# V first in each pair of heads, and scale and shift behind the experts applied to the turned x

**Profiler page.** One profiled execution on the slowest core, in us unless ns is written; L12 is line 12 of the kernel. 1 busy time (PEld: TensorE's weight loads), 2 busy tenths in 40 slices (PEclk: granted clock), 3 DMA queues, 4 the chain that ended last, 5 costly groups with the idle time before them and its releaser, 6 DMA issues. The chain is left out here.

```text
span 6142.3 us, 97277 instructions
## 1 busy us (share of the span) xinstructions
PE 5043.7 (82%) x40497; PEld 2668.7 (43%) x40497; DVE 2275.0 (37%) x3749; ACT 1155.7 (19%) x2032; POOL 456.3 (7%) x397
## 2 busy tenths in 40 slices
PE   6787848995997765799498989999499998966788
PEld 3444422233356632232243449999444443322243
DVE  1333430003305643000462666666632641433331
ACT  0222200011211220000141222222211112412111
POOL 0000000001010000000121000000000332211100
PEclk8898969996998877899799989999799999988999
DMA  3101157664134434766332342323420223568621
GB/s 134 49 30 43 72 202 268 232 220 134 54 111 132 147 117 171 270 241 233 131 94 75 102 127 64 76 63 76 156 82 25 71 80 112 198 238 282 241 84 50
DMA packets 570004, 811.74 MB, mean 132 GB/s; under 512 B 174688, under 2 KB 321504, under 8 KB 569000
## 3 DMA queue, kind: packets, MB, share of 16 engines
q1 hardware_dynamic: 505688, 639.70, 31.6%
q0 software_dynamic: 26240, 95.43, 4.4%
q10 hardware_dynamic: 37712, 71.35, 3.2%
HBM read 1367.83 MB, written 199.82 MB: 255 GB/s over the span
## 5 line engine op out<-in xcount | busy, mean ns | idle before, releaser
L644 PE MATMUL na_acc<-xT,na_w 128*128 128x512 f32 x448 | 227.3, 657 | 99.0 <-DMA na_w<-in_na_w_in 90.1
L158 PE MATMUL ri_acc<-xT,ri_w 128*128 128x512 f32 (+1 forms) x576 | 255.0, 602 | 11.3 <-DMA ri_w<-in_even_w_in 11.3
L882 PE MATMUL op_acc<-op_w,op_m 128*128 128x512 f32 x512 | 224.5, 595 | 0.0
L158 PE MATMUL mi_acc<-xT,mi_w 128*96 128x512 f32 (+1 forms) x512 | 223.1, 596 | 0.0
L4162 PE MATMUL le_gp<-le_g,xT 128*128 128x512 f32 x512 | 220.9, 593 | 0.0
L777 DVE SCALAR_TENSOR_TENSOR na_e<-na_s,na_bs 128x256 f32<-128x256 f32 (+1 forms) x96 | 47.1, 491 | 381.7 <-PE na_t L670 327.3
L158 PEld LDWEIGHTS ri_acc<-xT,ri_w 128*128 128x128 f32 (+1 forms) x576 | 109.4, 191 | 156.6 <-issue 145.1
L644 PEld LDWEIGHTS na_acc<-xT,na_w 128*128 128x128 f32 x448 | 89.5, 209 | 201.0 <-issue 107.0
L213 PE MATMUL hi_acc<-hi_T,hi_S 128*128 128x512 f32 x384 | 170.1, 593 | 0.0
L1426 PE MATMUL moe1e_u_ps<-moe1w_wu,moe1e_xb 128*32 128x512 f32 x1280 | 147.2, 613 | 24.4 <-DMA moe1w_wu<-in_exp_w_up 14.9
L1426 PE MATMUL moe0e_u_ps<-moe0w_wu,moe0e_xb 128*32 128x512 f32 x1280 | 146.8, 612 | 20.5 <-DMA moe0w_wu<-in_exp_w_up 11.4
(11 more groups left out here) (729 smaller groups left out, 9390.7 us busy)
## 6 DMA issues: line engine op xcount, KB each, us to landing
x_tm<-in_exp_w_gate SPq DMA_DIRECT2D x80, 2048.0 KB
xT<-in_exp_w_gate SPq DMA_DIRECT2D x80, 2048.0 KB
moe0w_wu<-in_exp_w_up SPq DMA_DIRECT2D x80, 2048.0 KB
moe0e_wd<-in_exp_w_down SPq DMA_DIRECT2D x80, 2048.0 KB
moe1w_wu<-in_exp_w_up SPq DMA_DIRECT2D x80, 2048.0 KB
moe1e_wd<-in_exp_w_down SPq DMA_DIRECT2D x80, 2048.0 KB
scratch_rk_f<-ri_out POOLq DMA_DIRECT2D x8, 2048.0 KB, 7.0
sc_rx<-scratch_rk_f SPq DMA_DIRECT2D x32, 512.0 KB, 4.8
```

Of the source, the lines that this page charges most:

```text
L158: mm = pe.matmul(self.acc[i % 2][0:n, h * BANK:(h + 1) * BANK], self.wbuf[i % 3][:, k, 0:n], self.rhs[:, k, h * BANK:(h + 1) * BANK], star ...
L644: mm = pe.matmul(acc[:, h * BANK:(h + 1) * BANK], wt[:, u, :], xT[:, u, h * BANK:(h + 1) * BANK], start=(u == 0), stop=(u == KD - 1))
L882: mm = pe.matmul(acc[:, n % AHEAD, h * BANK:(h + 1) * BANK], m[:, k, n * P:(n + 1) * P], wb[k][:, h * BANK:(h + 1) * BANK], start=(k == 0) ...
```

**Timings so far.**

| what | value |
|---|---|
| time, median of 3 runs | 6148.16 us (6140.32 to 6148.86) |
| profiled execution: time, span | 6144.08 us, 6142.3 us |
| mean granted TensorE clock | 0.902 |
| busy: PE, DVE, ACT, POOL | 82%, 37%, 19%, 7% |
| attention stage | 40 to 640 us |
| highest rate in one of the 40 slices | 282 GB/s |

**Computes.**

```python
def na_mixer(x, w_in, rpb, mem_k, mem_v):
    h = x @ w_in
    q, k, v, q_mem = jnp.split(h, [NA_W, 2 * NA_W, 3 * NA_W], axis=-1)
    y = neighbourhood_attention(q * NA_DH ** -0.5, k, v, rpb)   # 12 heads of 64, 8 x 16 windows
    return jnp.concatenate([y, memory_attention(q_mem, mem_k, mem_v)], axis=-1)

# in each of the first two layers
x = layer_norm(ALPHA * x + mixed @ w_out[i], ln_g[i, 0], ln_b[i, 0])
x = layer_norm(ALPHA * x + moe(x, ...), ln_g[i, 1], ln_b[i, 1])
```

**Modification.**

- Attention: the tiles of a pair come in the order V, Q, K. `shift_v` waits for the first of them, the scores for the third.
- `add_and_norm`: no scale and shift of `x_tm`. ScalarE applies both when it copies the turned block out of PSUM, by eight activations with a scale and a bias per partition; the gains are loaded by a small transfer in place of two broadcasts of 512 KB. VectorE's `scale` comes one block later.
- `x_tm` gets scale and shift in the next `project_and_norm` (`op1`, `op2`): GpSimd multiplies and adds per block, with two broadcasts of 512 KB at the head of that stage's queue.

```diff
-    tiles = [w_v[...] for j in range(PAIRS) for kind in range(3)]
+    tiles = [w_v[...] for j in range(PAIRS) for kind in (2, 0, 1)]
...
                 def shift_v(j):
-                    sp.wait_ge(projected, 3 * j + 3)
+                    sp.wait_ge(projected, 3 * j + 1)
...
                 def score(g):
-                        pe.wait_ge(projected, 3 * j + 2)
+                        pe.wait_ge(projected, 3 * j + 3)
...
+class LateGains:
...
+    def load(self, sp):
+        for i, v in enumerate((self.g, self.b)):
+            sp.dma_start(self.wide[:, i, :], v.rearrange("(a d) -> a d", a=1).to_broadcast(list(self.wide[:, i, :].shape))).then_inc(self.loaded, 16)
+
+    def apply(self, pool, n):
+        x = self.x_tm[:, n, :]
+        pool.wait_ge(self.loaded, 32)
+        pool.tensor_tensor(x, x, self.wide[:, 0, :], ALU.mult).then_inc(self.scaled, 1)
+        pool.wait_ge(self.scaled, n + 1)
+        pool.tensor_tensor(x, x, self.wide[:, 1, :], ALU.add).then_inc(self.shifted, 1)
...
 project_and_norm
+                    if late:
+                        dve.wait_ge(late.shifted, n + 1)
...
 add_and_norm
-                def spread(n):
-                    dve.wait_ge(centred, n + 1)
-                    link(dve.tensor_tensor(x_tm[:, n, :], x_tm[:, n, :], gb[:, 0, :], ALU.mult))
-                    dve.tensor_tensor(x_tm[:, n, :], x_tm[:, n, :], gb[:, 1, :], ALU.add).then_inc(normed, 1)
...
+                for n in range(NT):
+                    add(n)
                     if n >= 1:
-                        spread(n - 1)
-                    if n < NT:
-                        scale(n)
+                        scale(n - 1)
+                scale(NT - 1)
...
-                        act.activation(xT[:, :, (n - 2) * P:(n - 1) * P], tp[:, n % 2], ACT.Copy).then_inc(kept, 1)
+                        for k in range(KD):
+                            row = act.activation(xT[:, k, (n - 3) * P:(n - 2) * P], tp[:, (n - 3) % 2, k, :], ACT.Identity,
+                                                 bias=gains[:, 1, k:k + 1], scale=gains[:, 0, k:k + 1])
+                        row.then_inc(kept, 1)
...
-                    pe.wait_ge(normed, n + 1)
+                    pe.wait_ge(centred, n + 1)
```

More of the change, by code:

```diff
@@ L541, in neighbourhood_attention @@
     w_v = w.rearrange("(k p) f -> p k f", p=P)
-    tiles = [w_v[:, :, kind * W + j * P:kind * W + (j + 1) * P] for j in range(PAIRS) for kind in range(3)]
+    tiles = [w_v[:, :, kind * W + j * P:kind * W + (j + 1) * P] for j in range(PAIRS) for kind in (2, 0, 1)]
     tiles += [w_v[:, :, 3 * W + i * P:3 * W + (i + 1) * P] for i in range(2)]
@@ L587, in place, with by_token @@
             j, kind = divmod(i, 3)
-            return mq[:, kind, :] if j == PAIRS else (qs, ks, ves)[kind][j % 2][:]
+            return mq[:, kind, :] if j == PAIRS else (ves, qs, ks)[kind][j % 2][:]
+        def by_token(i):
+            return i < 3 * PAIRS and i % 3 == 0
         with s.block() as block:
@@ L636, in project @@
                 def project(i, piece):
-                    kind, wt = i % 3, wbuf[i % 3]
+                    wt = wbuf[i % 3]
                     if piece == 0:
@@ L641, in project @@
                     for u in range(piece * KD // PIECES, (piece + 1) * KD // PIECES):
-                        if kind < 2:
+                        if not by_token(i):
                             for h in range(T // BANK):
@@ L677, in mix @@
                     if n == 0:
-                        pe.wait_ge(projected, 3 * j + 3)
                         pe.wait_ge(vo_loaded[j % 2], 16 * BLOCKS * QR * (j // 2 + 1))
@@ L708, in keep_projection @@
                     out = place(i)
-                    if i < 3 * PAIRS and i % 3 == 0:
+                    if i < 3 * PAIRS and i % 3 == 1:
                         by_block = out.rearrange("p (g b a c) -> p g a b c", g=GROUPS, b=BLOCKS, a=QR)
@@ L715, in keep_projection @@
                     else:
-                        act.activation(out.rearrange("p n q -> p (n q)") if i % 3 == 2 else out, acc[:], ACT.Copy).then_inc(projected, 1)
+                        act.activation(out.rearrange("p n q -> p (n q)") if by_token(i) else out, acc[:], ACT.Copy).then_inc(projected, 1)
                 def keep(g):
@@ L837, in load, with __init__, project_and_norm @@
         sp.dma_start(self.nrm[:], norm.rearrange("(a d) -> a d", a=1).to_broadcast([P, norm.shape[0]])).then_inc(self.loaded, 16)
-def project_and_norm(nc, name, mixed, w, x_tm, alpha, xT, ident, g, b, early=None, embedding=None):
+class LateGains:
+    def __init__(self, s, g, b, x_tm):
+        self.g, self.b, self.x_tm = g, b, x_tm
+        self.wide = s.sb("late", [P, 2, x_tm.shape[2]])
+        self.loaded, self.scaled, self.shifted = (s.sem(f"late_{n}") for n in ("loaded", "scaled", "shifted"))
+    def load(self, sp):
[7 more added lines that the diff above has]
+        pool.tensor_tensor(x, x, self.wide[:, 1, :], ALU.add).then_inc(self.shifted, 1)
+def project_and_norm(nc, name, mixed, w, x_tm, alpha, xT, ident, g, b, early=None, embedding=None, norm=None):
     z, gate_rows = mixed if isinstance(mixed, tuple) else (None, None)
@@ L849, in project_and_norm @@
         E = early.chunks if early else 0
-        late = s.sb("w", [P, KD - E, F]) if E < KD else None
-        wb = [early.got[:, k, :] if k < E else late[:, k - E, :] for k in range(KD)]
+        rest = s.sb("w", [P, KD - E, F]) if E < KD else None
+        wb = [early.got[:, k, :] if k < E else rest[:, k - E, :] for k in range(KD)]
         gb = s.sb("gb", [P, 2, F])
@@ L865, in project_and_norm, with _ @@
             z_turned, opened, m_ready = (s.sem(n) for n in ("z_turned", "opened", "m_ready"))
+        late = LateGains(s, norm[0], norm[1], x_tm) if norm is not None else None
         with s.block() as block:
+            if late:
+                @block.gpsimd
+                def _(pool):
+                    for n in range(NT):
+                        late.apply(pool, n)
             @block.sync
             def _(sp):
+                if late:
+                    late.load(sp)
                 for k in range(KD):
@@ L960, in _, with add_and_norm @@
                         act.activation(xT[:, :, (n - 1) * P:n * P], tp[:], ACT.Copy).then_inc(kept, 1)
-def add_and_norm(nc, name, x_rows, x_tm, place, y_rows, alpha, xT, ident, g, b):
+def add_and_norm(nc, name, x_rows, x_tm, place, y_rows, alpha, xT, ident, by_row):
     NT, D = x_tm.shape[1], x_tm.shape[2]
@@ L968, in add_and_norm @@
         got = [s.sb(f"got{c}", [P, D]) for c in range(4)]
-        gb = s.sb("gb", [P, 2, D])
+        gains = s.sb("gains", [P, 2, KD])
         stats = s.sb("stats", [P, 2, H, 6])
@@ L977, in add_and_norm @@
         x_loaded = [s.sem(f"x_loaded{n}") for n in range(NT)]
-        gb_loaded, used, variances, roots, scales, centred, normed, turned, kept, chain = (
-            s.sem(n) for n in ("gb_loaded", "used", "variances", "roots", "scales", "centred", "normed", "turned", "kept", "chain"))
+        gains_loaded, used, variances, roots, scales, centred, turned, kept, chain = (
+            s.sem(n) for n in ("gains_loaded", "used", "variances", "roots", "scales", "centred", "turned", "kept", "chain"))
         items = [(n, i) for n in range(NT) for i in range(2)]
@@ L986, in _ @@
                     if n == 0:
-                        sp.dma_start(gb[:, 0, :], g.rearrange("(a d) -> a d", a=1).to_broadcast([P, D])).then_inc(gb_loaded, 16)
-                        sp.dma_start(gb[:, 1, :], b.rearrange("(a d) -> a d", a=1).to_broadcast([P, D])).then_inc(gb_loaded, 16)
+                        sp.dma_start(gains[:], by_row).then_inc(gains_loaded, 16)
             @block.gpsimd
@@ L1024, in scale, with centre @@
                                              op0=ALU.mult, op1=ALU.mult).then_inc(scales, 1)
-                    if n == 0:
-                        dve.wait_ge(gb_loaded, 32)
-                def spread(n):
-                    dve.wait_ge(centred, n + 1)
-                    link(dve.tensor_tensor(x_tm[:, n, :], x_tm[:, n, :], gb[:, 0, :], ALU.mult))
-                    dve.tensor_tensor(x_tm[:, n, :], x_tm[:, n, :], gb[:, 1, :], ALU.add).then_inc(normed, 1)
-                for n in range(NT + 1):
-                    if n < NT:
-                        add(n)
+                for n in range(NT):
+                    add(n)
                     if n >= 1:
-                        spread(n - 1)
-                    if n < NT:
-                        scale(n)
+                        scale(n - 1)
+                scale(NT - 1)
             @block.scalar
             def _(act):
-                for n in range(NT + 2):
+                def centre(n):
+                    c = n % 2
+                    act.wait_ge(scales, n + 1)
+                    act.activation(x_tm[:, n, :], x_tm[:, n, :], ACT.Identity, bias=shift[:, c:c + 1],
+                                   scale=rstd[:, c:c + 1]).then_inc(centred, 1)
```

(23 more changed lines are left out.)

**Estimate beforehand.** TensorE was taken to bound attention and VectorE to be the busy engine behind the experts; 95 + 30 - 8 = 117 us saved gives 6031 us. No range was given, only an unlikely slower case of about 6208 us.

**Outcome.** The edit saved 1.7% of the run time.

| | before | after |
|---|---|---|
| time, median | 6148.51 us | 6041.99 us (ratio 0.9827, 95% interval 0.981 to 0.9844) |
| span of the profiled execution | 6142.3 us | 6037.2 us |
| attention: copy of the last mixing product starts | 637.9 us | 552.6 us |
| first stage behind the experts: first gather to end of the last copy | 69.9 us | 59.5 us |
| the second such stage | 69.6 us | 59.1 us |

A forecast was written before the change was run, and what follows sets the result against it.

The forecast's parts named there:

- All six waits go: Attention, TensorE: the six waits for weights of about 13.7 us heading later projection rounds vanish, 82.2 us together.
- Attention: 95 us: Attention stage: total saving from the vanished waits for weights, 82.2 us, and faster first pieces, 13 us.
- slow first pieces: Attention: first piece after each wait takes 5.85 us against 3.70 us; about 2.2 us per round, 13 us in all.
- 15 us per stage behind the experts: Two stages behind the experts: VectorE loses 9.8 + 9.4 us of work; 15 us saved per stage, 30 us together.
- The gathers, named as a possible limit: Stages behind the experts: gathers, for which VectorE waited 10.9 us, may bind earlier; allowed for in the 15 us.
- Nothing for GpSimd's passes: Next projections: two passes on eight blocks, 2.56 us each, 41 us per stage, hidden while TensorE multiplies; counted as nothing.
- 8 us for the broadcasts: Next projections: two broadcasts ahead of the operands, 1 MB at 282 GB/s, cost 4 us per stage, 8 us together.

**Why the prediction was right, and which terms were off.**

The main cause of the 106.5 us is the place of the weight loads in SyncE's queue. Before, they stood behind the dealing of V, which waited for the last projection of the pair. So TensorE stood still about 13.7 us at the head of six rounds of projections. With V projected first, the queue passes the dealing early, and the wait for weights fell from 90.1 us to 8.4 us. The change in the attention alone took 6063.16 us beside 6151.26 us of the kernel before, 88 of the 106 us.

- "All six waits go": right, with its mechanism. With only the Q and K loads put ahead of the dealing, and V still last, the waits fell to 8.1 us and the time to 6051.78 us; with the whole change but the dealing late again, they came back to 87.8 us and the one run took 6129.28 us. It is the queue that counts, not the order of the projections.
- "Attention: 95 us", 82 us of waits and 13 us of slow first pieces: the term was too large. It measured 85.3 us between the two traces, and 88 us in the times with the attention alone changed. The waits gave what was counted on, 81.7 us. Two sizes were off. The slow pieces behind the pauses were to give back 13 us; the projection's products became only 7.5 us shorter (318.5 to 311.0 us), since seven slow pieces turned up behind pauses of about 1.1 us, where the kernel before had two behind such short pauses. And the new order has a price that the sum left out: K comes last, and the scores of each pair wait for its copy, 6.1 us in six waits. A part came back where nothing was counted: the turns wait 14.3 us for VectorE instead of 17.9 us. With the Q and K loads put ahead and V last, one such slow piece is left and the scores do not wait for K's copy; that attention ends at 537.5 us, while with V first it ended between 548.0 and 552.6 us in three traces.
- "15 us per stage behind the experts", from 19.2 us less work for VectorE: mis-sized, 10.4 and 10.5 us (69.9 to 59.5 us, 69.6 to 59.1 us). The step that failed was the tail. In the first stage VectorE's stretch from its first to its last sum with a gathered row became 13.9 us shorter (48.3 to 34.4 us), but what follows it grew from 12.4 to 16.6 us. The eight activations take 2.88 us per block against 1.00 us, and ScalarE's program runs three blocks behind VectorE, so that it still had three blocks to copy, 8.5 us, when it had centred the last one. With one copy per block, and scale and shift left out, the stages took 53.3 and 53.1 us. So the eight activations cost 6 us per stage, more than the 4 us that the estimate had left for them and the gathers together. The gathers, named as a possible limit, were none: the wait for them is 11.9 us, 10.9 us before.
- "Nothing for GpSimd's passes" of scale and shift: right. They take 2.35 us each, and VectorE waited for none of them in either stage, because its first sum waits over 47 us for TensorE anyway.
- "8 us for the broadcasts" of scale and shift ahead of the operands: 7.2 us. TensorE's wait for the stage's operands is 17.6 to 17.7 us in `op1` and 18.8 to 19.2 us in `op2` in three traces with the broadcasts at the head of the queue, and 14.0 us and 15.1 to 15.6 us in three without.

The stage terms of the two traces give 85.3 + 20.9 - 7.2 = 99.0 us, and the spans differ by 105.1 us. The rest lies in stages that the change doesn't touch. The scans are 4.5 us shorter, and over six kernels with the same scans they range from 691.7 to 697.1 us; the second layer's expert blocks are 3.7 us shorter (462.8 us), but take 467.1 us in the kernel with the dealing late again, where they are the same. The four runs of the kernel before lie between 6140.32 and 6154.66 us. So that part is put down to variation between executions; it was not forecast, and no run isolates it.

**What to carry to other kernels.**

When an engine waits for a load that had a free buffer long before, look at what stands ahead of it in the queue that issues it: a transfer that waits for late data holds back every load behind it, and moving the loads ahead can be enough, without changing the order of the work: here that alone took 6051.78 us beside 6151.26 us. What it gives together with the change behind the experts was not measured. Work that is moved from the busiest engine to another is to be priced on that engine, tail included: per instruction as well as per element, and times the number of blocks by which its program runs behind.

**What was not expected of the hardware.**

A pause of about 1 us was followed by a slow piece at one time and not at another, in one and the same kernel. In the kernel after, behind two pauses for the copy of V:

```profile
280.00 5.36 PE L648 MATMUL na_acc<-xT,na_w 128*128 128x512 f32 x8 [1.09 <-ACT na_ve L719]
...
357.33 3.67 PE L648 MATMUL na_acc<-xT,na_w 128*128 128x512 f32 x8 [1.09 <-ACT na_ve L719]
```

TensorE was busy 2.22 of the 3 us ahead of either pause, at a granted clock of 1.00. The first piece ran at a mean granted clock of 0.68, between the two levels (0.5 is 1.2 GHz, 1.0 is 2.4 GHz), the second at 1.00. Of eleven such pauses of about 1.1 us from 122 to 512 us, seven were followed by a slow piece; with the Q and K loads put ahead and V last, one of six pauses of 1.09 to 1.28 us was. What tells them apart is open; no run here separates it.

Eight activations of 128 columns with a scale and a bias per partition cost 2.88 us in a row, a plain copy of the same 1024 columns in one activation 1.00 us: about 0.27 us more for each of the seven added instructions. The Trainium skill, "ScalarE: Activation LUTs", Rules for kernel authors, says to budget about 0.3 us per activation whose bias is an operand of 128x1, and 0.83 ns per element; an estimate from it for the eight is 3.2 us. The trace agrees in kind: at 2.88 us they are somewhat faster than the page.
